# Down weights of 32 experts in two transfers of 2 MB instead of four of 1 MB

**Profile.** How to read it: one execution, slowest core, us unless ns; L and a number is a source line. 1 busy time by engine, 2 the same in 40 slices (tenths; PEclk the granted TensorE clock), 3 DMA queues, 4 the chain that set the end, 5 groups by cost and what they waited for, 6 DMA issues and landing times.

```text
span 1107.3 us, 13157 instructions
## 1 busy us (share of the span) xinstructions
PE 1073.0 (97%) x5237; PEld 444.2 (40%) x5237; DVE 349.0 (32%) x652; ACT 191.0 (17%) x310; POOL 15.0 (1%) x39
## 2 busy tenths in 40 slices
PE   7999999999999999999999999999996999999996
PEld 5758553333333333333333333333332333333332
DVE  5854331122222222222222222222222122222233
ACT  3453211111111111111111111011111011111112
POOL 3100000000000000000000000000000000000000
PEclk9999989999999999999999999999997999999999
DMA  9652787999999999999999999999999899999993
GB/s 312 244 181 54 272 369 297 424 425 425 426 426 426 424 423 425 426 426 426 426 425 426 426 425 426 425 426 426 424 426 425 330 423 426 425 426 427 425 422 146
DMA packets 54096, 425.82 MB, mean 385 GB/s; under 512 B 7391, under 2 KB 14166, under 8 KB 21274
## 3 DMA queue, kind: packets, MB, share of 16 engines
q1 hardware_dynamic: 53368, 424.67, 92.6%
q0 software_dynamic: 512, 0.26, 0.1%
q10 hardware_dynamic: 162, 0.09, 0.0%
HBM read 422.69 MB, written 2.35 MB: 384 GB/s over the span
## 4 chain that ended last, share of the span: by engine, by line
PE 65%; DMA 32%; issue 1%; DVE 1%; ACT 0%; SPq 0%; DVEq 0%
DMA mem<-in_w_gu 29%; PE ps L1436 26%; PE ps L1452 12%; PE ps L1159 6%; PE ps L1459 5%; PE ps L1415 5%; PE ps L1317 3%; DMA mem<-in_w_down 2%; PE ps L1481 2%; PE ps L1205 1%; PE ps L1422 1%; DMA mem<-in_w_in 1%; PE ps L1498 1%; PE ps L1474 1%; PE ps L1376 0%
## 5 line engine op out<-in xcount | busy, mean ns | idle before, releaser
L1436 PE MATMUL ps<-mem 128*64 128x512 f32 x2048 | 463.5, 600 | 14.2 <-issue 8.6
L1436 PEld LDWEIGHTS ps<-mem 128*64 128x64 f32 x2048 | 142.1, 138 | 304.2 <-issue 288.5
L1452 PE MATMUL ps<-mem 128*64 128x512 f32 x1024 | 225.7, 592 | 1.4 <-DMA mem<-in_w_down 1.4
L1052 DVE TENSOR_TENSOR mem<-ps,bguT 128x512 f32<-128x512 f32 x64 | 41.2, 686 | 360.2 <-PE ps L1481 359.4
L1078 DVE TENSOR_TENSOR yacc<-ps,yacc 128x1024 f32<-128x1024 f32 x93 | 108.1, 1218 | 133.2 <-PE ps L1459 133.2
L1452 PEld LDWEIGHTS ps<-mem 128*64 128x64 f32 x1024 | 73.4, 137 | 146.3 <-issue 144.4
L1459 PE MATMUL ps<-mem 64*128 64x512 f32 x384 | 90.8, 606 | 0.0
L667 ACT ACTIVATE mem<-ps 128x512 f32<-128x512 f32 x32 | 19.1, 598 | 396.3 <-PE ps L1415 394.7
L1415 PE MATMUL ps<-mem 128*64 128x512 f32 x372 | 85.1, 592 | 0.0
L1159 PE MATMUL ps<-mem 128*128 128x280 f32 x256 | 64.4, 410 | 2.0 <-DMA mem<-in_w_in 2.0
L1039 DVE TENSOR_TENSOR mem<-slot_no,pos 128x192 f32<-128x192 f32 x32 | 11.5, 359 | 153.4 <-PE ps L1415 153.4
(11 more groups left out here) (299 smaller groups left out, 486.3 us busy)
## 6 DMA issues: line engine op xcount, KB each, us to landing
mem<-in_w_gu SPq DMA_DIRECT2D x128, 2048.0 KB, 22.2
mem<-in_w_down SPq DMA_DIRECT2D x128, 1024.0 KB, 22.5
mem<-in_w_in SPq DMA_DIRECT2D x5, 2048.0 KB, 18.1
mem<-in_w_out SPq DMA_DIRECT2D x1, 4096.0 KB, 13.7
mem<-in_state_gla SPq DMA_DIRECT2D x8, 128.0 KB, 2.5
mem<-v_rows SPq DMA_DIRECT2D x4, 256.0 KB, 4.9
out_gla_s<-mem SPq DMA_DIRECT2D x8, 128.0 KB
yacc<-in_x_prompt SPq DMA_DIRECT2D x1, 512.0 KB, 5.4
```

The source lines that it names most:

```text
L1052: dve.tensor_tensor(hS[:, n, :].rearrange("p (k s) -> p k s", k=8), turned[:, n], bguT[:, 8 * n:8 * n + 8, bass.ds(e_of(i - 1), 1)].broadc ...
L1436: last = pe.matmul(ps[S * w:S * w + S, n, :], xT[:, k % 4, k // 4, :], weights[:, col:col + 512], start=(k == 0), stop=(k == KD - 1))
L1452: last = pe.matmul(ps[S * w:S * w + S, bank, :], acts[:, k, :], weights[:, col:col + 512], start=(k == 0), stop=(k == KD - 1))
```

**Timings so far.**

- time, median of 3: 1108.48 us
- profiled execution: its time, its span: 1109.13 us, 1107.3 us
- mean granted TensorE clock: 0.984
- TensorE matmul busy: 1073.0 us (97%)
- VectorE, ScalarE busy: 349.0 us, 191.0 us
- DMA over the span: 425.82 MB, mean 385 GB/s
- 300 to 700 us: DMA share, rate: 1.01, 425 to 426 GB/s
- gate and linear loads: 128 of 2048 KB, median 22.2 us from issue to landing
- down loads: 128 of 1024 KB, median 22.5 us
- the chain that ended last: PE 65%, DMA 32% of the span

**Reference program.**

```python
def expert_block(args):                       # D_MODEL = D_FF = 1024, 32 experts
    tok, e = args
    xb = u_pad[tok]
    gu = xb @ w_gu[e] + b_gu[e]               # w_gu[e]: 1024 x 2048
    gate = jnp.minimum(gu[:, :D_FF], SWIGLU_LIMIT)
    lin = jnp.clip(gu[:, D_FF:], -SWIGLU_LIMIT, SWIGLU_LIMIT)
    act = (lin + 1.0) * gate * jax.nn.sigmoid(SWIGLU_ALPHA * gate)
    return act @ w_down[e] + b_down[e]        # w_down[e]: 1024 x 1024
```

**Change tried.** Rows 0 to 511 and 512 to 1023 of an expert's down weights become one transfer each of 2 MB: partition p gets the four neighbouring rows 4p to 4p+3 of its half, 16 KB in one run. Pieces 9 and 11 have no transfer of their own any more; TensorE waits for piece 8 or 10, and SyncE loads over a buffer when its second half was used. The transposes of the activations and of the gate and linear bias take every fourth column to match. The loads of the last expert's down weights stay four of 1 MB, with two of each four rows.

```diff
-        def half_of(e, p):
-            n = (e * 6 + 8 + (p - 8) // 2) % (NSLOT // 2)
-            return pairs[:, n, 2048 * (p % 2):2048 * (p % 2) + 2048]
+        def down_of(e, p):
+            return pairs[:, (e * 6 + 8 + (p - 8) // 2) % (NSLOT // 2), :]
             def down(p, i, e):
                 r = (p - 8) * 2 * P
-                src = A["w_down"][0, bass.ds(e_of(i), 1), r:r + 2 * P, :].rearrange("e (p k) n -> p (e k) n", p=P)
-                load(half_of(e, p).rearrange("p (k n) -> p k n", k=2), src, f"piece_in{p}")
+                src = A["w_down"][0, bass.ds(e_of(i), 1), r:r + 4 * P, :].rearrange("e (p k) n -> p (e k) n", p=P)
+                load(down_of(e, p).rearrange("p (k n) -> p k n", k=4), src, f"piece_in{p}")
             down(DN[0], 0, 0)
-            down(DN[1], 0, 0)
             sp.wait_ge(sem("used0"), 1)
             down(DN[2], 0, 0)
-            down(DN[3], 0, 0)
...
-                for p in DN:
+                for p in DOWN:                      # DOWN = DN[::2], pieces 8 and 10; in ahead
                     landed(p, e - 1)
                     sp.wait_ge(sem("used2" if p < DN[2] else "used4"), e)
                     down(p, e - 1, e - 1)
...
-                for p in DN:
-                    sp.wait_ge(sem(f"used{p}"), i - 1)
+                for p in DOWN:                      # in in_turn
+                    sp.wait_ge(sem(f"used{p + 1}"), i - 1)
                     down(p, i - 1, e - 1)
...
-                r = (p - 8) * 2 * P
+                r = (p - 8) // 2 * 4 * P            # the last expert's loads: two of each four rows
...
-                    pe.wait_ge(sem(f"piece_in{p}"), 16 * (i - 1) + 16)
-                    weights = half_of(e - 1, p)
+                    pe.wait_ge(sem(f"piece_in{p - p % 2}"), 16 * (i - 1) + 16)
+                    weights = down_of(e - 1, p)[:, 2048 * (p % 2):2048 * (p % 2) + 2048]
...
-                    last = pe.transpose(..., guS[:, 2 * P * (f // 2) + f % 2:2 * P * (f // 2 + 1):2], ident[:, :])
+                    last = pe.transpose(..., guS[:, 4 * P * (f // 4) + f % 4:4 * P * (f // 4 + 1):4], ident[:, :])
```

More of the change, by code:

```diff
@@ L53, in hybrid_layer_kernel @@
     DN = list(range(8, 12))
+    DOWN = DN[::2]
     ctx = ExitStack()
@@ L418, in _ @@
                 sp.wait_ge(sem("used0" if p < DN[2] else "used2"), n + 1)
-                r = (p - 8) * 2 * P
+                r = (p - 8) // 2 * 4 * P
                 load(end_half(p).rearrange("p (k n) -> p k n", k=2),
-                     A["w_down"][0, bass.ds(e_of(n), 1), r:r + 2 * P, :].rearrange("e (p k) n -> p (e k) n", p=P), "end_in_a" if p < DN[2] else "end_in_b")
+                     A["w_down"][0, bass.ds(e_of(n), 1), r:r + 4 * P, :].rearrange("e (p k) n -> p (e k) n", p=P)[:, 2 * (p % 2):2 * (p % 2) + 2, :], "end_in_a" if p < DN[2] else "end_in_b")
             sp.wait_ge(sem("y_ready"), 1)
@@ L1387, in turn_bgu @@
                 for f in range(8):
-                    last = pe.transpose(ps[:, 3, NE * (8 * half + f):NE * (8 * half + f + 1)], spread[rows, 2 * P * (f // 2) + f % 2:2 * P * (f // 2 + 1):2], ident[rows, rows])
+                    last = pe.transpose(ps[:, 3, NE * (8 * half + f):NE * (8 * half + f + 1)], spread[rows, 4 * P * (f // 4) + f % 4:4 * P * (f // 4 + 1):4], ident[rows, rows])
                 last.then_inc(sem("bgu_turned"), 1)
@@ L1480, in turn_gu @@
                 for f in range(8):
-                    last = pe.transpose(ps[:, 2 + f // 4, (f % 4) * P:(f % 4 + 1) * P], guS[:, 2 * P * (f // 2) + f % 2:2 * P * (f // 2 + 1):2], ident[:, :])
+                    last = pe.transpose(ps[:, 2 + f // 4, (f % 4) * P:(f % 4 + 1) * P], guS[:, 4 * P * (f // 4) + f % 4:4 * P * (f // 4 + 1):4], ident[:, :])
                 last.then_inc(sem("gu_turned"), 1)
```

**Outcome.** The kernel needs nearly the same time, 0.35% less.

The changed kernel takes 1104.40 us, the median of 18 runs, against 1108.43 us for the kernel before in as many: 4.0 us less, ratio 0.9965 with a 95% interval of 0.9958 to 0.9972.

A forecast was written before the change was run, and what follows sets the result against it. The prediction took the weight stream to bound the kernel where the change acts. About 0 us of stream gain and 0.2 us at the change of loops made 1108.5 + 0.2 = 1108.7 us; it predicted 1108.6 us, range 1106.0 to 1111.5.

The forecast's parts named there:

- that 8 KB packets move no more slowly than 16 KB ones: Weight stream: mostly 8 KB packets ran at 434 GB/s, 16 KB ones at 425, so the gain is about 0 us.
- The rival that the prediction priced: Weight stream slower with 16 KB packets: 0.2 us on each of about 30 experts, 1114 us; chance of slower 0.15.
- That the stream bounds the kernel: Where the change acts: an expert costs 29.5 us of DMA before 815 us, a body on TensorE 28.2 us.
- TensorE's wider step in the transposes: Transposes reading every fourth element: estimated 0.55 us more an expert, inside the 1.3 us by which TensorE is faster.
- the 0.55 us an expert: Estimated extra TensorE time: another 69 ns of weight load on each of eight transposes.
- the later second megabyte of a down transfer: Down piece complete up to 2.5 us later; TensorE delays the stream perhaps 0.2 us, at the change of loops alone.
- the later release: A down piece's buffer comes free one half later; with 13 us in the queue, that doesn't empty it.

**Why the prediction was wrong.**

**The cause of the gain.** The kernel is faster because its down weights move in packets of 16 KB instead of 8 KB, and the stream's time grows with the number of packets beside the bytes. An expert has 256 data packets fewer, and its stream takes 29.35 instead of 29.50 us. From about 194 us, where the stream reaches its full rate, to 1089 us, less a pause of some 7 us at the change of loops, there are (895 - 7) / 29.5 = 30 experts: 30 x 0.15 = 4.5 us. The kernel became 4.0 us faster, and in the two profiles the last packet of weights moves 4.0 us earlier. With the two large transfers but packets of 8 KB the kernel took 1108.65 us, at the old 29.5 us an expert; with the old transfers and all gate and linear weights in packets of 8 KB too it took 8.85 us more than the kernel before. What is called a packet here is also one unbroken run of memory per partition; the runs changed both together, so which of the two costs the time is open.

**The step that failed: that 8 KB packets move no more slowly than 16 KB ones, so that the stream gains about 0 us.** It was read from two neighbouring stretches of 9.9 us, 434 GB/s with mostly 8 KB packets and 425 with 16 KB packets alone. Such a stretch can't show it. One packet of 16 KB more or less at its edge on each of 16 engines is 0.26 MB, 6% of its 4.2 MB. The lines on the weights' queue in the same two views hint at it (packets, MB, their time as a share of what the 16 engines had):

```profile
q1 hardware_dynamic: 483, 4.29, 103.4%
...
q1 hardware_dynamic: 290, 4.19, 99.8%
```

Packets counted to the first stretch took 103.4% of its time, so part of what they moved may belong outside it; set against the engines' busy time the order is already the other way, 4.29 / 1.034 = 4.15 MB against 4.19 / 0.998 = 4.20. Over 500 us the rates are 421 GB/s with all packets of 8 KB, 425 with a third of the bytes in them, and 428 with none: the difference is 1.5% from end to end (213.78 against 210.59 MB) and has the other sign. So half as many down packets save 0.15 us an expert, where the prediction's sum has 0. The rival that the prediction priced, a stream that gets slower with 16 KB packets (1114 us), rested on the same two stretches and falls with them.

**That the stream bounds the kernel** was right for the kernel before. Its chain of waits goes through the transfers from 490 us to the end of the loop and comes back to one for the last down weights, a body on TensorE takes 28.2 us before and after, and the time follows the price of an expert's stream up and down. In the changed kernel the two are level at the end: TensorE uses the last weights at 1085.11 us, at most 0.6 us after the last packet of them, and its chain from 833.38 us on has no transfer in it. There a still faster stream would bring only what it brings ahead of 833.38 us.

**That TensorE's wider step in the transposes stays off the path** was right, but the 0.55 us an expert that were put down for it didn't come: the weight load takes 210 ns with every fourth column and 209 with every second.

**That the later second megabyte of a down transfer costs 0.2 us at the change of loops** was too small, and no working was given for it. From TensorE's last wait for gate and linear weights to the end of the loop 24.69 us became 26.40, so 1.7 us. With the same coarse transfers and 8 KB packets TensorE waited there too, 1.23 us for the second pair, at no loss in the total (1108.65 us). Within the loop the later release left no hole in the stream, as predicted: from 300 to 800 us its packets took 100.4% of the engines' time.

The Trainium skill, page "DMA: Bandwidth & Descriptors", section "Why small descriptors are slow (HBM only)", tells of a fixed overhead of about three cycles for each packet. The runs show a cost per packet as well: at 8 to 16 KB it is still 0.57 ns of the stream, or an estimated 9 ns on each of 16 engines (0.57 x 16). Whether it is that overhead no run here shows. The same page, section "Rules for kernel authors", asks for at least 1 MiB per transfer for the best bandwidth. In these runs nothing was gained beyond: with the down weights in packets of 8 KB, transfers of 1 MB and of 2 MB both gave a stream of 425 GB/s.

**What to carry to other kernels.**

Where a stream of weights keeps the DMA engines busy and sets the end, count its packets as well as its bytes: lay the weights out so that each partition reads a longer run of neighbouring rows (16 KB instead of 8 KB here; longer ones weren't run), and let the other operand's features follow. Expect the gain to be packets saved times the price of one, here 0.57 ns, as long as the engine that uses the weights doesn't become the limit, and don't expect any from joining transfers of 1 MB. To compare two rates that may differ by one per cent, take a stretch of many periods, never one of a single transfer.

**What had not been expected of the hardware.**

Splitting each 2 MB down transfer into two of 1 MB by halves of the partitions made the kernel take about half as long again, 1632.8 to 1700.1 us instead of 1108.8, with 269 GB/s from 300 to 800 us instead of 428. The same page of the Trainium skill, "DMA: Bandwidth & Descriptors", section "Rules for kernel authors", says that transfers to disjoint halves of the partitions share the same engines and advises one transfer over all 128; the run agrees with the advice. Why the price was so high is open.

Twelve products between the two loops took 8.61 us before and 7.07 after; with the two large transfers in packets of 8 KB they took 6.24 us, and with all packets of 8 KB 7.96, so this didn't follow the packets. The median of one was 1056 ns in the kernel before and 587 ns in the changed kernel (minimum/median/maximum):

```profile
L1498 PE MATMUL ps<-mem x12: 587/1056/1057, 840.8 to 848.3; 32*128 32x512 f32 x12
```

```profile
L1496 PE MATMUL ps<-mem x12: 587/587/1056, 839.9 to 845.9; 32*128 32x512 f32 x12
```

The two values are two levels of TensorE's granted clock. Before the change it is 0.96 of full speed in the mean from 840.8 to 843 us and 0.50, which is 1.2 GHz, from there to the last product; after the change it is 1.00, 2.4 GHz, until 843 us and 0.50 only from 845 us. TensorE had waited 0.57 us ahead of these products in both. Whether the fall comes later by chance or by the coarser waits ahead of it four profiles can't tell: both kernels with these waits have the shorter times. A single profile of this kernel is therefore worth no better than 1 to 2 us in its total; the price of an expert's stream is much sharper.
